# A new order of work around the two attention loops of a three-block forward pass, and six tiles moved from VectorE to GpSimd

## The chip, the cores and the metric

The kernel runs on one core of a Trainium2 chip. The metric is the device time of one execution in microseconds. All arithmetic is float32. TensorE (PE) multiplies each large product in three passes over float32 numbers that are split into a high and a low part.

## The reference

Three blocks follow one another on a token matrix x of 256 x 1024: an "even" mixer (sliding-window attention with sinks beside an attention of three branches), an "odd" mixer, and a second kind of block with stick-breaking attention, convolutions and a gated feed-forward. Cut to what the change touches:

```python
def even_mixer(h, w_in, w_out, ...):            # layer 0
    qa, ka, va, za, qb, kc, vc, ks, vs, kw, vw, gb, zb = split(h @ w_in)
    oa = swa_sink_attention(qa, ka, va, sinks, cos, sin) * silu(za)
    ob = nsa_attention(qb, kc, vc, ks, vs, kw, vw, gb, ...) * silu(zb)
    return concat([oa, ob]) @ w_out
# inside nsa_attention: the compressed branch
    k_cmp, v_cmp = compress_mlp(kc_blocks), compress_mlp(vc_blocks)   # gelu(u @ w1) @ w2
    p_cmp = masked_softmax(q @ k_cmp.T * scale, mask_c)

def odd_mixer(h, w_in, w_out, cos, sin):        # layer 1
    q, k, v, z = split(h @ w_in)                # 16 heads of 64
    return (moba_attention(q, k, v, cos, sin) * silu(z)) @ w_out
# every block starts with a norm, and the first two are modulated and gated by c:
    h = rms_norm(x) * (1 + scale) + shift ;  x = x + gate * mixer(h)  # scale, shift, gate: silu(c) @ w_ada + b_ada
```

With 256 tokens every block selection keeps all blocks, so both attentions are plain causal (or windowed) softmax over at most 256 keys.

## The kernel before

All engines run programs of their own that are written out by hand and meet in semaphores. Each engine's instructions go in the order in which they are written; nothing reorders them.

**Weights.** `piece_table` lists the weight pieces (128 x 2048 float32, 1 MB) in the order in which SyncE fetches them. Most go into RAW, a ring of three; some conditioning pieces (`ada...`) have places of their own (`areas`). A piece for a large product is *split*: ScalarE copies RAW to WH (L1105, `highs(n)` makes all splits below number n), then VectorE subtracts WH from RAW into WL (L1576, `lows(n)`). WH and WL are rings of four, and RAW's slot is free after the subtraction. A high and a low part of the activations lie in HH and HL. So `by_tokens` (24 matmuls of 512 columns) and `by_features` (48 of 256) use L435, L436 and L437 for the three products. Splits 0 to 15 belong to layer 0 (8 and 9 are `za`, 15 the last of `wo0_1`). Layer 1 starts at split 16 (`odd_first`): q1_0, k1_0, v1_0, the first half of z1_0, then q1_1, k1_1 and so on to `wo1_0` and `wo1_1` (32 to 35).

**Attention.** `attention(layer, extra)` is a loop over pairs of heads on PE, ScalarE and VectorE alike, 12 pairs in layer 0 and 8 in layer 1. In step i PE makes the scores of pair i (L598, L605), then what `extra` lists for that step, then weighs the values of pair i-2 (L637, L641) and transposes the probabilities of pair i-1 (`probs_turn`, L517). VectorE takes the peaks (L1710, L1711) of pair i and normalises pair i-1 (L1728, L1737), then its `extra`. ScalarE takes the exponentials of pair i (L1196 to L1199), its `extra`, and copies the transposed probabilities of pair i-1 (L1161). The score banks hold one pair, so the scores of the next wait for the exponentials. `extra` holds the projections, conditioning rows (L535), gates (`gate_half` L1161 and L1182, `gate` L1745), and the splits. A finished pair of heads becomes an HH block (`high_heads`, L1218) and an HL block (`low_heads`, L1762), at steps that `high_step` sets; `output` multiplies them by `wo`.

**Hidden layer.** `hidden` and `hidden_out` on VectorE (L1682 to L1702) with `hidden_tanh` on ScalarE (L1294) are the gelu of the compressed branch, `compressed_scores` (L734) its scores, into two banks.

**Norms.** For norm n and token half t VectorE makes the mean (`stat`, L1586), GpSimd (POOL) raises it to -1/2 (L1084), VectorE scales x into XH (`hat`, L1591), PE transposes XH (`norm_turn`, L517), ScalarE and VectorE evict half each (`evict_norm`), and the HH and HL parts follow.

## Time and profile before

| what | value |
|---|---|
| median of 3 runs | 805.66 us (798.77 to 807.38) |
| profiled execution | 805.66 us, its span 803.8 us |
| mean granted TensorE clock | 0.985 |
| PE busy | 757.8 us (94%) |
| VectorE (DVE) busy | 499.2 us (62%) |
| ScalarE (ACT) busy | 383.3 us (48%) |
| GpSimd (POOL) busy | 28.3 us (4%) |
| HBM traffic | 180 GB/s over the span |

The busy shares are averages over many stages. PE's 94% says that nearly all of the span is its work, and that what another engine does matters only where PE waits for it. The timeline gives for each instruction its start, its duration, and in brackets how long its engine had stood idle and which instruction ended that.

### The profile page before, as it was taken

What the parts mean: (1) busy time and instruction counts of PE and PEld (TensorE: products, weight loads), DVE (VectorE), ACT (ScalarE), POOL (GpSimd) and SP (SyncE); (2) the same over time, 40 slices, a digit from 0 to 9 for tenths busy, and PEclk for the clock granted to TensorE, in tenths of its full rate; (3) what the DMA queues carried; (4) which work ended last, traced back from release to release, by engine and by line L of the source; (5) the groups of instructions that cost most, each with busy time, mean ns of one, the idle gap of its engine ahead of it and who ended that gap; (6) DMA issues with size and microseconds to landing.
All of it is one profiled execution on the core that took longest, in us unless ns stands there. A gap on an engine that the chain in (4) does not pass through costs nothing.

```text
span 803.8 us, 12251 instructions
## 1 busy us (share of the span) xinstructions
PE 757.8 (94%) x5042; PEld 646.3 (80%) x5042; DVE 499.2 (62%) x692; ACT 383.3 (48%) x587; POOL 28.3 (4%) x40
## 2 busy tenths in 40 slices
PE   5789999999899899996999999999999999999998
PEld 2477787467688678674899999999877999999886
DVE  1375777743865664757458999955867554555441
ACT  2463565633444455644463435379536544344320
POOL 3000000100000000002200000000000000000000
PEclk9899999999999999999999999999999999999999
DMA  9983646660547336334264455541535445544611
GB/s 368 368 324 113 254 157 245 258 258 1 209 153 265 117 110 246 106 105 167 103 250 172 158 210 172 196 157 48 197 123 210 151 170 204 210 166 156 242 66 52
DMA packets 21542, 145.46 MB, mean 181 GB/s; under 512 B 2464, under 2 KB 2624, under 8 KB 4976
## 3 DMA queue, kind: packets, MB, share of 16 engines
q1 hardware_dynamic: 20736, 142.32, 47.6%
q0 software_dynamic: 480, 1.32, 0.6%
q8 instruction: 40, 0.66, 0.3%
q10 hardware_dynamic: 272, 1.05, 0.3%
q14 instruction: 14, 0.11, 0.0%
HBM read 143.63 MB, written 1.05 MB: 180 GB/s over the span
## 4 chain that ended last, share of the span: by engine, by line
PE 77%; DVE 10%; ACT 5%; issue 3%; DMA 3%; POOL 1%; DVEq 0%; ACTq 0%; POOLq 0%
PE banks L435 22%; PE banks L436 21%; PE banks L437 21%; DVE WL L1576 5%; PE banks L517 4%; PE banks L535 2%; ACT WH L1105 2%; DMA ROTS<-in_weights_dram 1%; PE banks L598 1%; PE banks L550 1%; PE banks L637 1%; DVE HL L1613 1%; PE banks L605 1%; DMA CST<-in_consts_dram 1%; ACT PROBS L1199 1%
## 5 line engine op out<-in xcount | busy, mean ns | idle before, releaser
L1576 DVE TENSOR_TENSOR WL<-RAW,WH 128x2048 fp32r<-128x2048 f32 x107 | 242.8, 2280 | 81.9 <-ACT WH L1105 81.4
L1105 ACT ACTIVATE WH<-RAW 128x2048 fp32r<-128x2048 f32 x107 | 203.5, 1906 | 96.6 <-PE banks L437 71.2
L435 PE MATMUL banks<-HH,WH 128*128 128x256 f32 x768 | 218.6, 285 | 0.6 <-DVE WL L1576 0.6
L436 PE MATMUL banks<-HL,WH 128*128 128x256 f32 x768 | 217.8, 284 | 0.0
L437 PE MATMUL banks<-HH,WL 128*128 128x256 f32 x768 | 217.8, 284 | 0.0
L435 PE MATMUL banks<-WH,HH 128*128 128x512 f32 (+1 forms) x336 | 135.4, 403 | 16.4 <-DVE HL L1613 6.3
L435 PEld LDWEIGHTS banks<-HH,WH 128*128 128x128 f32 x768 | 148.0, 193 | 1.3 <-DVE WL L1576 1.2
L436 PEld LDWEIGHTS banks<-HL,WH 128*128 128x128 f32 x768 | 148.0, 193 | 0.1
L437 PEld LDWEIGHTS banks<-HH,WL 128*128 128x128 f32 x768 | 147.9, 193 | 0.0
L436 PE MATMUL banks<-WL,HH 128*128 128x512 f32 (+1 forms) x336 | 132.3, 394 | 0.0
L437 PE MATMUL banks<-WH,HL 128*128 128x512 f32 (+1 forms) x336 | 132.0, 393 | 0.0
L435 PEld LDWEIGHTS banks<-WH,HH 128*128 128x128 f32 x336 | 64.3, 191 | 35.1 <-issue 11.2
L437 PEld LDWEIGHTS banks<-WH,HL 128*128 128x128 f32 x336 | 64.2, 191 | 13.4
L436 PEld LDWEIGHTS banks<-WL,HH 128*128 128x128 f32 x336 | 64.2, 191 | 11.6
L1992 DVE SCALAR_TENSOR_TENSOR QT<-HB,COL,QT 128x256 f32<-128x256 f32 x120 | 49.1, 481 | 0.0
L1197 ACT ACTIVATE PROBS<-banks,NM 128x128 f32<-128x128 f32 x40 | 14.7, 366 | 42.7 <-DVE NM L1711 42.7
L435 PE MATMUL banks<-WH,AH 128*128 128x512 f32 x88 | 34.8, 396 | 0.0
L436 PE MATMUL banks<-WL,AH 128*128 128x512 f32 x88 | 34.8, 395 | 0.0
L437 PE MATMUL banks<-WH,AL 128*128 128x512 f32 x88 | 34.8, 395 | 0.0
L1084 POOL TENSOR_TENSOR RS<-MS,HALFNEG 128x1 f32<-128x1 f32 (+1 forms) x16 | 15.6, 978 | 433.4 <-DVE MS L1586 282.7
L1460 ACT ACTIVATE BIG<-banks,GBH 128x256 f32<-128x256 f32 x24 | 10.1, 471 | 34.0 <-PE banks L437 34.0
L1161 ACT ACTIVATE PROBS<-banks 128x384 f32<-128x384 f32 x40 | 17.7, 495 | 17.7 <-PE banks L517 17.5
(263 smaller groups left out, 868.3 us busy)
## 6 DMA issues: line engine op xcount, KB each, us to landing
RAW<-in_weights_dram SPq DMA_DIRECT2D x114, 1024.0 KB, 4.9
BIG<-in_weights_dram SPq DMA_DIRECT2D x6, 1024.0 KB, 7.4
ROTS<-in_weights_dram SPq DMA_DIRECT2D x4, 1024.0 KB, 8.6
PROBS<-in_weights_dram SPq DMA_DIRECT2D x2, 1024.0 KB, 8.1
RAW<-in_weights_dram SPq DMA_DIRECT2D x2, 816.0 KB, 6.3
GATE<-in_weights_dram SPq DMA_DIRECT2D x3, 512.0 KB, 7.8
X<-in_x_dram ACTq DMA_DIRECT2D x1, 1024.0 KB, 5.8
QT<-in_weights_dram SPq DMA_DIRECT2D x1, 1024.0 KB, 13.7
```

Of the source, the lines that this page charges most:

```text
L435: pe.matmul(out_, lhsT=w[0], rhs=x[0], start=start, stop=False, **more)
L436: pe.matmul(out_, lhsT=w[0], rhs=x[1], start=False, stop=False, **more)
L437: return pe.matmul(out_, lhsT=w[1], rhs=x[0], start=False, stop=stop, **more)
L517: mm = pe.transpose(bank[:, j * P:(j + 1) * P], src, ident)
L535: mm = pe.matmul(bank[32 * k:32 * k + 32, :], lhsT=CACT[:, kk:kk + 1].to_broadcast([P, 32]), rhs=raw_block(name, half, k), start=(half == ...
L1084: pool.tensor_tensor(RS[:, n, 0:w], MS[:, n, 0:w], HALFNEG[:, 0:w], ALU.pow).then_inc(rstds, 1)
L1105: do(act.activation(WH[:, s % SPLIT_RING, 0:kb * width], RAW[:, slot[n] % RAW_RING, 0:kb * width], ACT.Copy), high_done)
L1161: ps.drain(act.activation(dst, src, ACT.Copy, scale=scale), use)
L1197: do(act.activation(PR[:, u % 4, 0:P], bank[:, 0:P], ACT.Exp, scale=-1.0, bias=NM[:, u, 0:1], accum_out=DEN[:, u, 0:1]))
L1460: ins = act.activation(GT[:, f, :], bank[:, b * S:(b + 1) * S], ACT.Tanh, scale=0.5, bias=GBH[:, f:f + 1])
L1576: do(dve.tensor_tensor(WL[:, s % SPLIT_RING, w], RAW[:, slot[n] % RAW_RING, w], WH[:, s % SPLIT_RING, w], ALU.subtract), low_done)
L1992: ins = dve.scalar_tensor_tensor(CV[:, b, :], src, wk, CV[:, b, :], ALU.mult, ALU.add)
```

## The change

Line numbers from here on are of the kernel before unless a piece is marked as of the one after, whose lines are some lower. The change has six parts.

1. The order of the pieces in layer 1: ada1_4 now comes before q1_1, ada1_5 between the two halves of v1_1, and v1_1 ahead of the second half of z1_0.
2. PE's steps of the second attention: two conditioning rows, k1_1 and v1_1 move up to steps 0 to 2, the three z1 projections to steps 3 to 5, the gate rows to step 6; step 7 has nothing of its own. The wait for v1_1 joins the others of `second_half`. ScalarE and VectorE follow, with splits 28 to 35 a step or two earlier.
3. `high_step`: heads are copied to HH from step 6 on in both layers. In layer 1 the first four no longer stand ahead of the rest of the step's work.
4. In layer 0 the hidden layer moves ahead of the attention loop, between splits 7 and 8 on both engines; VectorE's split 15 moves from step 7 to step 6.
5. `compressed_scores` makes all scores of the first bank and then all of the second.
6. Six of the eight `hat` tiles (n1, n2, n3) are made by GpSimd.

```diff
-    t += rows("q1_0", "k1_0", "v1_0") + z1[:1] + rows("q1_1", "k1_1") + z1[1:2] + ada(1, 4) + last + z1[2:]
-    t += ada(1, 5) + list(out_[0]) + list(out_[1])
+    t += rows("q1_0", "k1_0", "v1_0") + z1[:1] + ada(1, 4) + rows("q1_1", "k1_1") + last[:1] + ada(1, 5)
+    t += last[1:] + z1[1:] + list(out_[0]) + list(out_[1])
...
-            return max(last_pair(layer, o) + 3, 7) if layer else max(last_pair(layer, o) + 3, 6 + o)
+            return max(last_pair(layer, o) + 3, 6)
...
-                banks = [ps.open(pe, "proj", f"cmp.{half}") for half in range(2)]
-                for t in range(NT):
-                    for j in range(B_HEADS // 2):
-                        a = (t * (B_HEADS // 2) + j) * NC
-                        for half, bank in enumerate(banks):
-                            r = slice(HD * half, HD * half + HD)
+                for half in range(2):
+                    bank = ps.open(pe, "proj", f"cmp.{half}")
+                    r = slice(HD * half, HD * half + HD)
+                    for t in range(NT):
+                        for j in range(B_HEADS // 2):
+                            a = (t * (B_HEADS // 2) + j) * NC
                             mm = pe.matmul(bank[:, a:a + NC], lhsT=QT[r, 4 + j, t * P:(t + 1) * P],
                                            rhs=KCT[r, j // 2, :], start=True, stop=True)
...
+                          3: [lambda: by_features("z1_0", 1)], 4: [lambda: by_features("z1_1", 0)],
+                          5: [lambda: by_features("z1_1", 1)], 6: [lambda: gate_rows(1)],
+                          8: [lambda: half_tokens("wo1_0", 0, 0, use="y1.0.0", heads=KB)],
...
                 pool.tensor_tensor(RS[:, n, 0:w], MS[:, n, 0:w], HALFNEG[:, 0:w], ALU.pow).then_inc(rstds, 1)
+                if name[:2] in ("n1", "n2", "n3"):
+                    pool.wait_ge(rstds, n + 1)
+                    t = int(name[-1])
+                    pool.tensor_scalar(XH[:, t, :], X[:, t, :], RS[:, n, 0:1], None, ALU.mult).then_inc(x_hat, 1)
...
             head_turn("qa", 1)
-            highs(9)
+            highs(8)
...
+            hidden_tanh(0)
+            hidden_tanh(1)
+            highs(9)
...
             rotate("qa", 1)
+            lows(8)
+            hidden(0)
+            hidden_out(0)
+            hidden(1)
+            hidden_out(1)
             lows(9)
...
-                    ahead = KB // 2 if layer == 1 else 0
-                    for o in range(ahead):
-                        if high_step(layer, o) + 1 == i - a:
-                            low_heads(layer, o)
                     for what in extra.get(i - a, ()):
                         what()
-                    for o in range(ahead, KB):
+                    for o in range(KB):
                         if min(high_step(layer, o) + 1, b - a + 3) == i - a:
                             low_heads(layer, o)
...
-                          5: [lambda: row_in(0, 5)], 6: [lambda: gate(3)], 7: [lambda: row_in(1, 0), lambda: lows(16)],
+                          5: [lambda: row_in(0, 5)], 6: [lambda: gate(3), lambda: lows(16)], 7: [lambda: row_in(1, 0)],
...
             stat("n1", 0)
-            hat("n1", 0)
             lows(odd_first + 1)
```

VectorE just ahead of the first attention and in its step 0, before (WL rows are splits, V rows the hidden layer, NM rows the peaks):

```order
L1576 TENSOR_TENSOR WL<-RAW,WH 128x2048 x2
L1710 TENSOR_REDUCE NM<-banks 128x2
L1711 TENSOR_REDUCE NM<-banks 128x2
L1715 TENSOR_TENSOR NM<-NM,NSINK 128x4
L1682 COPY V<-banks 128x60
L1684 TENSOR_TENSOR V<-V 128x60
```

The same place after:

```order
L1576 TENSOR_TENSOR WL<-RAW,WH 128x2048
L1682 COPY V<-banks 128x60
L1684 TENSOR_TENSOR V<-V 128x60
...
L1702 COPY V<-V 128x8x15 x2
L1576 TENSOR_TENSOR WL<-RAW,WH 128x2048
L1710 TENSOR_REDUCE NM<-banks 128x2
```

The 13 rows of the hidden layer moved in between the two splits and ahead of the peaks.

VectorE at the end of step 6 and in step 7 of the first attention, before (ZS<-ZT is a gate, DEN and PROBS the normalisation, BIG a conditioning row):

```order
L1745 SCALAR_TENSOR_TENSOR ZS<-ZT,ZS 128x512
L1710 TENSOR_REDUCE NM<-banks 128x2
L1711 TENSOR_REDUCE NM<-banks 128x2
L1728 RECIPROCAL DEN<-DEN 128x4
L1732 TENSOR_TENSOR DEN<-DEN,G 128x4
L1737 TENSOR_TENSOR PROBS<-PROBS,DEN 128x2x128
L1737 TENSOR_TENSOR PROBS<-PROBS,DEN 128x2x256
L1599 TENSOR_TENSOR BIG<-BIG,banks 128x512
L1576 TENSOR_TENSOR WL<-RAW,WH 128x2048
```

The same place after:

```order
L1745 SCALAR_TENSOR_TENSOR ZS<-ZT,ZS 128x512
L1576 TENSOR_TENSOR WL<-RAW,WH 128x2048
L1710 TENSOR_REDUCE NM<-banks 128x2
L1711 TENSOR_REDUCE NM<-banks 128x2
L1728 RECIPROCAL DEN<-DEN 128x4
L1732 TENSOR_TENSOR DEN<-DEN,G 128x4
L1737 TENSOR_TENSOR PROBS<-PROBS,DEN 128x2x128
```

The split moved from behind the normalisation to ahead of the peaks.

PE from step 6 to the output projection of the second attention, after; before, a `by_features` of 48 matmuls stood in step 6 and another one with a conditioning row in step 7 between the L605 and L637 rows, and the gate rows (L566) in step 8:

```order
L605 MATMUL banks<-MASK 128x2x128 x2
L566 MATMUL banks<-BIG,QUADS 128x512 x2
L637 MATMUL banks<-PROBS,V 64x256 x2
L641 MATMUL banks<-PROBS,V 64x128 x2
L517 MATMUL banks<-CST,PROBS 128x128 x6
L598 MATMUL banks<-KT,QT 128x128 x2
L598 MATMUL banks<-KT,QT 128x256 x2
L605 MATMUL banks<-MASK 128x2x128 x2
L637 MATMUL banks<-PROBS,V 64x256 x2
L641 MATMUL banks<-PROBS,V 64x128 x2
L517 MATMUL banks<-CST,PROBS 128x128 x6
L435 MATMUL banks<-WH,HH 128x512
```

VectorE in step 7 of the second attention and behind it, after; before, the four HL blocks stood ahead of this split:

```order
L1737 TENSOR_TENSOR PROBS<-PROBS,DEN 128x2x256
L1758 TENSOR_TENSOR ZS<-banks,ZS 128x256
L1576 TENSOR_TENSOR WL<-RAW,WH 128x2048
L1762 TENSOR_TENSOR HL<-ZS,HH 128x256 x4
L1728 RECIPROCAL DEN<-DEN 128x4
```

The long rows left steps 6 and 7 on PE, while each of VectorE's steps 4 to 7 still has a split.

## Rows read from the trace of the kernel before

**Rows 1.** Busy time per engine, granted clock (PEclk) and DMA of three stretches.

```profile
280.00:290.00 10.00, 8.16 (x54) 7.43 (x55) 7.99 (x15) 6.48 (x20) 0.00 (x0) 0.83 0.31 107
319.61:322.42 2.81, 2.81 (x25) 1.99 (x25) 0.69 (x1) 2.61 (x3) 0.00 (x0) 1.00 0.09 38
331.63:333.51 1.88, 1.88 (x6) 0.58 (x4) 1.79 (x5) 1.88 (x4) 0.00 (x0) 1.00 0.00 0
```

**Rows 2.** Timeline of DVE, PE and ACT, start of the first attention: start, duration.

```profile
78.86 2.29 DVE L1576 TENSOR_TENSOR WL<-RAW,WH 128x2048 fp32r<-128x2048 f32 x1 [4.96 <-ACT WH L1105]
82.68 2.29 DVE L1576 TENSOR_TENSOR WL<-RAW,WH 128x2048 fp32r<-128x2048 f32 x1 [1.53 <-ACT WH L1105]
...
88.71 0.22 DVE L1682 COPY V<-banks 128x60 f32<-128x60 f32 x1
...
90.26 0.36 DVE L1702 COPY V<-V 128x120 f32<-128x120 f32 x2
...
85.03 0.39 PE L435 MATMUL banks<-HH,WH 128*128 128x256 f32 x1 [0.59 <-DVE WL L1576]
...
99.94 0.44 PE L517 MATMUL banks<-CST,PROBS 128*128 128x128 f32 x2 [1.16 <-ACT QT L1161]
...
89.71 0.25 ACT L1294 ACTIVATE V<-V 128x60 f32<-128x60 f32 x1 [1.35 <-DVE V L1688]
```

**Rows 3.** Timeline of PE: the compressed scores, and eight matmuls of like size.

```profile
120.12 1.96 PE L734 MATMUL banks<-V,QT 64*128 64x15 f32 x32 [1.65 <-ACT ZS L1161]
...
76.23 0.97 PE L702 MATMUL banks<-CST,GATE 128*128 128x30 f32 x8
```

**Rows 4.** Timeline of ACT, PE and DVE, steps 6 to 10 of the first attention.

```profile
146.41 1.94 ACT L1105 ACTIVATE WH<-RAW 128x2048 fp32r<-128x2048 f32 x1
...
150.13 0.84 PE L517 MATMUL banks<-CST,PROBS 128*128 128x128 f32 x6
...
150.50 2.28 DVE L1576 TENSOR_TENSOR WL<-RAW,WH 128x2048 fp32r<-128x2048 f32 x1
...
160.07 1.06 PE L535 MATMUL banks<-RAW,CACT 128*32 128x512 f32 x8 [1.22 <-DMA RAW<-in_weights_dram]
...
166.52 1.06 PE L535 MATMUL banks<-ROTS,CACT 128*32 128x512 f32 x8 [1.34 <-DMA ROTS<-in_weights_dram]
```

**Rows 5.** Timeline of POOL, DVE and PE around the norms.

```profile
144.16 2.66 POOL L1070 MEMSET BIG<- 128x3072 f32 x1 [102.20 <-PE banks L566]
...
366.28 2.53 POOL L1084 TENSOR_TENSOR RS<-MS,HALFNEG 128x1 f32<-128x1 f32 x1 [9.46 <-DVE MS L1586]
372.68 0.55 POOL L1084 TENSOR_TENSOR RS<-MS,HALFNEG 128x1 f32<-128x1 f32 x1 [3.87 <-DVE MS L1586]
...
366.12 2.28 DVE L1576 TENSOR_TENSOR WL<-RAW,WH 128x2048 fp32r<-128x2048 f32 x1
...
211.38 0.75 DVE L1591 TENSOR_SCALAR KT<-X,RS 128x1024 f32<-128x1024 f32 x1 [0.66 <-POOL RS L1084]
...
214.56 0.71 PE L517 MATMUL banks<-CST,KT 128*128 128x128 f32 x5
```

**Rows 6.** Timeline of PE, DVE and ACT in the second attention.

```profile
281.36 0.52 PE L517 MATMUL banks<-CST,PROBS 128*128 128x128 f32 x3 [2.13 <-DVE PROBS L1737]
...
335.08 0.50 PE L435 MATMUL banks<-WH,HH 128*128 128x512 f32 x1 [1.56 <-ACT GATE L1161]
...
315.71 0.42 DVE L1710 TENSOR_REDUCE NM<-banks 128x2 f32<-128x256 f32 x1
...
316.84 1.03 DVE L1737 TENSOR_TENSOR PROBS<-PROBS,DEN 128x256 f32<-128x256 f32 x2
...
318.26 0.21 ACT L1199 ACTIVATION_READ_ACCUMULATOR PROBS<-banks,NM 128x1 f32 x1
...
320.94 1.90 ACT L1105 ACTIVATE WH<-RAW 128x2048 fp32r<-128x2048 f32 x1
...
334.43 1.09 ACT L1161 ACTIVATE GATE<-banks 128x512 f32<-128x512 f32 x2
```

More of the change, by code:

```diff
@@ L650, in second_half @@
             def second_half():
-                for use in ("q1_1.0.T", "q1_1.1.T", "k1_1.0.T", "k1_1.1.T"):
+                for use in ("q1_1.0.T", "q1_1.1.T", "k1_1.0.T", "k1_1.1.T", "v1_1.0", "v1_1.1"):
                     ps.wait_drained(pe, use)
@@ L662, in attention @@
                         what()
-                    if layer == 1 and i - 2 - a == KB // 2:
-                        for t in range(NT):
-                            ps.wait_drained(pe, f"v1_1.{t}")
                     if a <= i - 2 < b:
@@ L726, in compressed_scores @@
                 ps.wait_drained(pe, "qb.1.T")
-                banks = [ps.open(pe, "proj", f"cmp.{half}") for half in range(2)]
-                for t in range(NT):
-                    for j in range(B_HEADS // 2):
-                        a = (t * (B_HEADS // 2) + j) * NC
-                        for half, bank in enumerate(banks):
-                            r = slice(HD * half, HD * half + HD)
+                for half in range(2):
[4 more added lines that the diff above has]
+                            a = (t * (B_HEADS // 2) + j) * NC
                             mm = pe.matmul(bank[:, a:a + NC], lhsT=QT[r, 4 + j, t * P:(t + 1) * P],
                                            rhs=KCT[r, j // 2, :], start=True, stop=True)
-                            if (t, j) == (NT - 1, B_HEADS // 2 - 1):
-                                ps.fill(mm, f"cmp.{half}")
+                    ps.fill(mm, f"cmp.{half}")
             def compressed_turn():
@@ L819, in _ @@
                 ps.wait_drained(pe, use)
[L821 removed]
+            attention(1, {0: [lambda: by_tokens("q1_1", 0), lambda: conditioning_row(1, 4, "out"),
+                              lambda: by_tokens("q1_1", 1)],
                           1: [lambda: head_turn("q1_1", 0), lambda: by_tokens("k1_1", 0),
[L823 to L829 removed]
+                              lambda: head_turn("q1_1", 1), lambda: by_tokens("k1_1", 1)],
+                          2: [lambda: head_turn("k1_1", 0), lambda: by_tokens("v1_1", 0),
+                              lambda: conditioning_row(1, 5, "out"),
+                              lambda: head_turn("k1_1", 1), lambda: by_tokens("v1_1", 1)],
+                          3: [lambda: by_features("z1_0", 1)], 4: [lambda: by_features("z1_1", 0)],
+                          5: [lambda: by_features("z1_1", 1)], 6: [lambda: gate_rows(1)],
+                          8: [lambda: half_tokens("wo1_0", 0, 0, use="y1.0.0", heads=KB)],
                           9: [lambda: half_tokens("wo1_1", 0, 0, use="y1.0.1", heads=KB)]})
@@ L1226, in attention @@
                         what()
-                    ahead = KB // 2 if layer == 1 else 0
-                    for o in range(ahead):
-                        if high_step(layer, o) == i - a:
-                            high_heads(layer, o)
                     if a <= i - 1 < b:
                         probs_copy(i - 1)
-                    for o in range(ahead, KB):
+                    for o in range(KB):
                         if high_step(layer, o) == i - a:
@@ L1306, in compressed_exp @@
                 do(act.activation(CE[:, :, :, :], CE[:, :, :, :], ACT.Exp, scale=SCALE), cmp_exp)
[L1308 removed]
+            attention(0, {0: [lambda: highs(10)],
                           1: [lambda: gate_half("za.0", 0), lambda: head_turn("qb", 0), lambda: highs(11)],
@@ L1772, in attention @@
                         heads_out(layer, i - 3)
-                    ahead = KB // 2 if layer == 1 else 0
-                    for o in range(ahead):
-                        if high_step(layer, o) + 1 == i - a:
-                            low_heads(layer, o)
                     for what in extra.get(i - a, ()):
                         what()
-                    for o in range(ahead, KB):
+                    for o in range(KB):
                         if min(high_step(layer, o) + 1, b - a + 3) == i - a:
@@ L1884, in compressed_probs @@
                                      CM[:, 3, :, :].unsqueeze(3).to_broadcast([P, NT, B_HEADS, NC]), ALU.mult), cmp_probs)
-            attention(0, {0: [lambda: hidden(0), lambda: hidden_out(0), lambda: hidden(1), lambda: hidden_out(1),
-                              lambda: rotate("qb", 0), lambda: lows(10)],
+            attention(0, {0: [lambda: rotate("qb", 0), lambda: lows(10)],
                           1: [lambda: gate(0), lambda: rotate("qb", 1), lambda: lows(11)], 2: [lambda: lows(13)],
```

46 lines of the change are left out of this document (15 added, 31 removed).

## The prediction

> **What bounds the kernel now.** I read the page first: TensorE (PE) works 757.8 us of the 803.8 us span (the table above), so time is made or lost only where PE stands still or runs at a lower clock. Then I listed PE's idle times and read, at those inside the stages that the diff touches, the timeline of all engines. An idle time in brackets behind a row is the engine's wait, and the name in it what ended it. The profiled execution took 805.66 us, 1.9 us more than its span, and is itself the median of the three runs (798.77 to 807.38), so I count from 805.66. The idle times that the change can reach are 0.59 and 1.16 us at the start of the first attention [rows 2], 1.65 us ahead of the compressed scores [rows 3], 1.22 and 1.34 us on weight transfers [rows 4], and 2.13 and 1.56 us in the second attention [rows 6]. That is 9.6 us, and about all that could be won there, beside the lower clock that follows some of them [rows 1]. The reader is to see a second thing in these rows: PE waits little because something long (a projection of some 6 us) stands in most steps of the attention loop, behind which ScalarE and VectorE finish the softmax and split the next weight piece.
>
> **Part A, the hidden layer ahead of the attention.** Now split 8 (the first half of za) is a ScalarE copy (1.9 us) and a VectorE subtraction from 82.68 to 84.97; PE wants it at 84.44 and starts at 85.03 [rows 2]. After the change the hidden layer stands between splits 7 and 8 on both engines. It starts when split 7 is done, 78.86 + 2.29 = 81.15. One of its two halves takes from 88.71 to 90.62, copies included, with the tanh inside at 89.71 [rows 2]; the other has no copies, 1.55 us. So the second tanh ends near 84.0 and the last copy near 84.7. ScalarE copies split 8 from 84.0 to 86.0, VectorE subtracts to 88.3, and PE starts near 88.4: +3.4 us. What comes back: the turn of the probabilities that waited 1.16 us for ScalarE's eviction of QT [rows 2] finds ScalarE ahead of PE; the eviction still needs PE's own turn, about 0.6 us with its hand-over, so I give back 0.7 of the 1.16. Sum **+2.7 us**.
>
> **Part B, compressed scores half by half.** The first half no longer waits for the bank that ScalarE empties, so it runs inside the 1.65 us. But the 32 matmuls now take 1.96 us, 61 ns each, with the two halves of the rows in turn [rows 3]. Matmuls of like size that all use the same rows take 0.97 us for 8, 121 ns each [rows 3]. If the 61 ns stay, the part wins 1.0 us; at 121 ns it takes from 118.5 to 122.4 against 122.08 now, +0.3. I take the nearest row, **+0.3 us**, and keep both ends.
>
> **Part C, split 15 one step earlier in the first attention.** ScalarE's copy for it is from 146.41 to 148.35 in both kernels. VectorE's subtraction (2.28 us) stands at 150.50 now, behind the softmax of the step; it moves ahead of it. So it runs to 150.65, and the peaks and the normalisation behind it take 2.1 us (315.71 to 316.84 + 1.03 [rows 6]) and 0.2 for the gate, to 152.95. PE asks for them at 150.13 [rows 4]: +2.8 us. Against it, RAW's ring slot of split 15 is free 2.1 us earlier and PE comes 2.8 later, so the transfers behind it have landed, and both transfer waits, 1.22 + 1.34 = 2.56, go. The four HH copies that move into one ScalarE step (high_step) and the four HL ones hide behind the next two conditioning rows. Sum **+0.3 us**.
>
> **Part D, the six normalised tiles on GpSimd.** VectorE needs 0.75 us for one [rows 5]. The trace has no such operation on GpSimd. From below: it fills 3072 columns in 2.66 us, so 1024 columns cost 0.9. From above: its one-column power takes 0.55 us [rows 5] where VectorE's small rows take 0.2 [rows 2], so three times 0.75, 2.2 us, and 2.8 if a split holds it up as well. I take 1.2, near the fill, since the power's cost is mostly fixed. At n1_1 and n2_1 the transposes come right behind the tile: 0.1 + 0.4 us late; at the other four PE is busy or the transpose half that it shares with ScalarE does not end sooner: 0. VectorE's free 0.75 us buys nothing, as it waits for those same transposes. Sum **+0.5 us**; with 0.9 us a tile it is 0, with 2.8 us a tile about +7.5 (1.65, 1.7, 1.3, 1.95 and 1.0 at five of the six, the slack of 2.4 at the last).
>
> One row speaks against this part. The power started at 366.28 took 2.53 us where the same instruction takes 0.55, and VectorE's split ran beside it from 366.12 to 368.40 [rows 5]. After the change the split comes right behind the statistic at n1_1 too, so its power ends 2.0 us later; PE's transposes there are due at 214.56, 2.4 us after the tile's end now [rows 5], which is why I count only 0.1. The Trainium skill (SBUF — State Buffer, "Who interferes with whom") states this as a lock: a VectorE instruction with two SBUF inputs and a GpSimd one that reads SBUF exclude each other, and the second waits for the whole of the first. By that rule the new tiles can also hold VectorE's splits up, at n1_0 and n3_0; without it part D would be 0.1 us cheaper at my 1.2 us a tile, so the sum hardly hangs on it. The trace agrees with the rule at this one place.
>
> **Part E, the second attention in a new order.** Nine projections and two conditioning rows fill the steps. Before, the last of them stands in step 7, now in step 5; steps 6 and 7 keep the weighing (0.8 us), the turn (0.8) and the scores (1.2), together 2.81 at full clock, and in step 6 the gate rows, 1.88 [rows 1]. What goes: 2.13 + 1.56 = 3.7 us of waits [rows 6], some 0.8 of small ones beside the first (the window behind it is busy for 8.16 us of 10 [rows 1], which leaves 0.5 beyond the long wait, and I allow 0.3 more), and the lower clock behind it (0.83 over 10 us [rows 1]), 1.7. So **-6.2 us**. What comes, counted from the end of the last projection, Z. ScalarE evicts, takes the tanh and copies a split: 3.2 us (319.61 [rows 1] to 322.84 [rows 6]); VectorE subtracts to Z + 5.5 and has peaks and probabilities at Z + 7.65. PE has 5.5 us of work in that time (0.8 + 0.8 + 1.2 + 1.9 + 0.8): 2.2 us idle. ScalarE's exponentials for the next pair end 0.6 us behind VectorE's probabilities (318.47 against 317.87 [rows 6]), at Z + 8.3, then it copies the next split to Z + 10.2 and the turned probabilities to Z + 11.05; PE waits 1.4 for these. VectorE subtracts to Z + 12.5, peaks and probabilities to Z + 14.6: PE waits 2.75. In step 7 ScalarE has exponentials, two gate evictions (1.1 [rows 6]) and the split's copy, to Z + 18.25; VectorE subtracts to Z + 20.55 and only then makes the HL tiles, because low_heads now stands behind the split. The output projection needs the first of them and PE was ready at Z + 15.4: 5.5 us idle. That is 2.2 + 1.4 + 2.75 + 5.5 = 11.85 us. Sum **+5.65 us**. The wait for v1_1's evictions, now asked before step 4's scores, finds them done since step 3. The moved transfers (ada1_4 and ada1_5 ahead of q1_1 and v1_1) cost nothing: their places are free when SyncE comes to them, and the split that each one passes is asked for a whole projection later.
>
> **The clock.** Behind the idle time that ends at 281.36 [rows 6] the clock over 10 us was 0.83 [rows 1], so 2.4 GHz for most of them and 1.2 GHz for the rest, which costs 1.7 us. I expect it once behind part A (4.0 us idle) and once behind part E, and no longer behind the 1.65 us of part B: **+1.7 us**.
>
> **Sum:** 2.7 + 0.3 + 0.3 + 0.5 + 5.65 + 1.7 = 11.15, and 805.66 + 11.15 = **816.8 us**.
>
> **The rivals.**
> (1) The short steps cost nothing. That needs the splits of steps 5 to 7 to be off the softmax's path: then VectorE reaches each normalisation before PE does, and part E is the -6.2 alone, with no clock lost: 816.8 - 11.85 - 1.7 = 803.3. For it: the new order brings v1_1's copies and splits earlier, and VectorE is only 62% busy over the span. Against it: its queue is in order and each split stands ahead of the peaks. It decides from 5.5 us per step, below which PE never waits.
> (2) On the other side, below 1%: as (1), and split 8 is not held up either, because VectorE has 4.96 us free ahead of split 7 [rows 2] and the hidden layer would fit there. That takes the 3.4 us off, and the clock lost there: 803.3 - 3.4 - 1.7 = 798.2. It fails if the layer is in line behind split 7, as the order shows.
> (3) A tile on GpSimd costs 2.8 us: 816.8 + 7.0 = 824.
> (4) The idle times of part E are there, but those of part C and A overlap with waits I did not see, and the clock does not fall: 816.8 - 1.7 - 3 = 812.
>
> **How the numbers follow.** My forecast 0.45, (1) 0.18, (2) 0.09, (3) 0.10, (4) 0.18. The range takes in (4), (1) and the bounds of B, and reaches up to most of (3): 803 to 823. Against 805.66, 1% is 8.1 us, about what a measurement of this kernel can tell from no change: slower means above 813.7. Slower: the forecast's most, 0.41, all of (3) and a third of (4), 0.57; faster by over 1%: 0.07; within 1%: 0.36.
>
> **What the profile after would show.** A: the first split behind the hidden layer ends near 88.3 and PE's first za matmul waits some 4 us. B: L731 x32 over 3.9 us (wrong if 2). C: an idle time of 2.8 us in PE's turn near 153 of the old count, and no wait on RAW or ROTS in the two conditioning rows behind it. D: a TENSOR_SCALAR on POOL of 0.9 to 2.8 us, six times, and a power of 2.5 us at n1_1. E: no wait until step 5, then some 2, 1.4, 2.8 and 5.5 us in PE. I am wrong above all if ScalarE or VectorE work ahead further than I traced, or if the clock behaves otherwise after the new gaps.

## The result, and the profile after

The changed kernel takes 826.7 us in the median of 4 runs (822.4 to 827.5), the kernel before 803.0 us (4 runs, 798.8 to 807.4): a ratio of **1.029**, 95% interval 1.023 to 1.035, so 18 to 28 us slower. I had forecast 816.8 us and a range up to 823. The direction was right, the size was not. The profiled execution of the changed kernel took 822.86 us (span 821.1, granted clock 0.973), which is 17.2 more than that of before.

The page splits these 17.2 us. Here is the head of section 1 of the page after:

```profile
span 821.1 us, 12251 instructions
PE 763.4 (93%) x5042; PEld 651.3 (79%) x5042; DVE 495.6 (60%) x686; ACT 384.3 (47%) x587; POOL 47.2 (6%) x46
```

PE's busy time rose from 757.8 to 763.4 us, though it executes the same matmuls, and its idle time (span minus busy) from 46.0 to 57.7 us. So 11.7 us are waits, and 5.6 us are matmuls that took longer (1.6 of them in part B below). POOL's busy time rose by 18.9 us.

**Part A.** Timeline of PE and VectorE, the first za matmul, the split ahead of it, and the turn that waited 1.16 us in [rows 2]:

```profile
86.66 0.39 PE L435 MATMUL banks<-HH,WH 128*128 128x256 f32 x1 [3.83 <-DVE WL L1576]
...
84.32 2.29 DVE L1576 TENSOR_TENSOR WL<-RAW,WH 128x2048 fp32r<-128x2048 f32 x1 [1.18 <-ACT WH L1106]
...
102.27 0.55 PE L517 MATMUL banks<-CST,PROBS 128*128 128x128 f32 x3 [0.36 <-ACT QT L1162]
```

The wait of 0.59 us became 3.83 and the one of 1.16 became 0.36: +2.4 us of idle time.

**Part B.** The compressed scores no longer wait. Timeline of PE, one row with 31 of the 32 matmuls:

```profile
120.73 3.47 PE L731 MATMUL banks<-V,QT 64*128 64x15 f32 x31
```

That is 112 ns each, against 61 ns in [rows 3]. The wait of 1.65 us turned into work, 1.6 us of it.

**Part C.** Timeline of PE, the turn in step 6 and the conditioning rows behind it, which waited 1.22 and 1.34 us in [rows 4]:

```profile
155.39 1.51 PE L517 MATMUL banks<-CST,PROBS 128*128 128x128 f32 x6 [2.93 <-DVE PROBS L1737]
...
164.29 1.92 PE L535 MATMUL banks<-RAW,CACT 128*32 128x512 f32 x16
...
169.93 1.04 PE L535 MATMUL banks<-ROTS,CACT 128*32 128x512 f32 x8
```

Both waits on transfers are gone, and one of 2.93 us has come.

**Part D.** Timeline of POOL at n1_1 and in the norms of the second token half, and of PE at n2_0 and n2_1:

```profile
212.71 2.54 POOL L1081 TENSOR_TENSOR RS<-MS,HALFNEG 128x1 f32<-128x1 f32 x1 [11.03 <-DVE MS L1586]
215.35 2.85 POOL L1085 TENSOR_SCALAR KT<-X,RS 128x1024 f32<-128x1024 f32 x1
...
386.41 2.85 POOL L1085 TENSOR_SCALAR KT<-X,RS 128x1024 f32<-128x1024 f32 x1
...
371.36 0.63 PE L517 MATMUL banks<-CST,KT 128*128 128x128 f32 x4 [2.84 <-POOL KT L1085]
...
389.40 0.88 PE L517 MATMUL banks<-CST,KT 128*128 128x128 f32 x3 [4.39 <-POOL KT L1085]
```

A tile takes 2.85 us at each of the six places, against VectorE's 0.75 [rows 5]. No VectorE instruction runs beside the one at 215.35, so the length is its own. PE waits for POOL 1.1, 1.7, 2.8, 4.4, 0.5 and 1.2 us; before, it waited for VectorE's tile at n2_0 and n2_1 only, 0.7 and 2.3 us. At n1_1 the power ahead of the tile took 2.54 us, where it took 0.54 before, and a split now runs beside it: 2.0 us more, which is above PE's whole wait of 1.7 us there.

**Part E.** Timeline of PE in steps 5 to 8 of the second attention:

```profile
330.83 0.85 PE L517 MATMUL banks<-CST,PROBS 128*128 128x128 f32 x6 [2.29 <-DVE PROBS L1737]
...
334.00 0.65 PE L637 MATMUL banks<-PROBS,V 128*64 128x256 f32 x4 [1.03 <-ACT PROBS L1162]
...
337.64 1.51 PE L517 MATMUL banks<-CST,PROBS 128*128 128x128 f32 x6 [2.77 <-DVE PROBS L1737]
...
343.68 0.77 PE L435 MATMUL banks<-WH,HH 128*128 128x512 f32 x1 [4.53 <-DVE HL L1762]
```

Four waits, 10.6 us, stand where no projection is left. The two of [rows 6] are gone.

**The clock.** Busy time per engine, then PEclk, by windows of 10 us:

```profile
80.00:90.00 10.00, 6.17 (x30) 5.36 (x29) 7.99 (x21) 4.54 (x14) 0.00 (x0) 0.85 0.81 318
120.00:130.00 10.00, 10.00 (x75) 7.50 (x77) 6.72 (x12) 5.78 (x16) 0.00 (x0) 0.83 0.04 16
150.00:160.00 10.00, 7.07 (x52) 3.65 (x48) 7.30 (x14) 5.33 (x17) 0.00 (x0) 0.83 0.54 212
330.00:340.00 10.00, 4.52 (x30) 3.17 (x30) 6.46 (x11) 8.69 (x25) 0.00 (x0) 0.81 0.56 203
340.00:350.00 10.00, 6.32 (x18) 4.42 (x20) 5.50 (x10) 1.94 (x4) 0.00 (x0) 0.51 0.30 107
380.00:390.00 10.00, 5.61 (x25) 4.40 (x25) 5.10 (x4) 1.15 (x2) 6.03 (x6) 0.87 0.87 315
390.00:400.00 10.00, 7.64 (x24) 6.06 (x23) 4.64 (x11) 3.26 (x8) 3.15 (x4) 0.67 0.06 20
```

0.51 is nearly the lower level, 1.2 of 2.4 GHz, for a whole 10 us: the turn at 337.64 takes 1.51 us for six transposes where the one at 330.83 took 0.85. Not all of these windows are new: the kernel before has 0.83 too from 120 to 130, behind the compressed scores, and from 380 to 390, behind the tile of n2_1. I had counted four times 1.7 us: lost behind parts A and E, won back behind part B and behind the old wait of 2.13 us [rows 6]. The last is won back, the windows from 280 to 300 are at 1.00.

### The profile page after: what moved, and what is told of

Its sections match the earlier page's. It is cut to its first block, busy times and chain, and to the rows that moved or that the text cites. A ratio compares the mean times of both kernels' runs of the same rounds, so it can differ in the third digit from the quotient of the medians.

```text
span 821.1 us, 12251 instructions
## 1 busy us (share of the span) xinstructions
PE 763.4 (93%) x5042; PEld 651.3 (79%) x5042; DVE 495.6 (60%) x686; ACT 384.3 (47%) x587; POOL 47.2 (6%) x46
## 4 chain that ended last, share of the span: by engine, by line
PE 80%; DVE 8%; ACT 4%; issue 4%; POOL 3%; DMA 1%; POOLq 0%; DVEq 0%; ACTq 0%
PE banks L435 22%; PE banks L437 21%; PE banks L436 21%; PE banks L517 4%; DVE WL L1576 3%; PE banks L535 3%; PE banks L598 2%; POOL KT L1085 2%; ACT WH L1106 2%; PE banks L637 1%; POOL RS L1081 1%; PE banks L550 1%; PE banks L605 1%; DMA CST<-in_consts_dram 1%; DVE HL L1613 1%
## 5 line engine op out<-in xcount | busy, mean ns | idle before, releaser
L435 PE MATMUL banks<-WH,HH 128*128 128x512 f32 (+1 forms) x336 | 137.5, 409 | 15.8 <-DVE HL L1613 4.8
L1081 POOL TENSOR_TENSOR RS<-MS,HALFNEG 128x1 f32<-128x1 f32 (+1 forms) x16 | 17.7, 1106 | 430.3 <-DVE MS L1586 279.3
L517 PE MATMUL banks<-CST,PROBS 128*128 128x128 f32 x120 | 20.1, 310 | 8.3 <-DVE PROBS L1737 8.0
```

Source lines behind the costliest of these rows:

```text
L435: pe.matmul(out_, lhsT=w[0], rhs=x[0], start=start, stop=False, **more)
L517: mm = pe.transpose(bank[:, j * P:(j + 1) * P], src, ident)
L1081: pool.tensor_tensor(RS[:, n, 0:w], MS[:, n, 0:w], HALFNEG[:, 0:w], ALU.pow).then_inc(rstds, 1)
```

## The experiments

Each ratio is to the kernel before, run on the same chip, with its 95% interval. A difference between two ratios is known to some 0.3%, 2 to 3 us.

### Each part by itself

**Part D alone** (`hats_alone`), as the edit of GpSimd's loop and the six `hat` calls shown in the change.

> The kernel before with part D alone: the six normalised tiles are made by GpSimd, everything else is as before. Theory 1 (the tile itself is slow on GpSimd, 2.85 us wherever it stands, also where VectorE is idle): six TENSOR_SCALAR rows of 2.85 us on POOL and PE waits of about 1.1, 1.7, 2.8, 4.4, 0.5 and 1.2 us for POOL, of which the kernel before has 0.7 and 2.3 already: 7 to 8 us slower than before (ratio 1.009 to 1.010), clock losses included. Theory 2 (my forecast's term: a tile costs about 1.2 us): ratio 1.000 to 1.001. Theory 3 (the 2.85 us come from the splits that the new orders put beside the tile, not from the tile): some of the six rows take about 1 us and the ratio stays below 1.005.

Measured: **1.0184** (1.0159 to 1.0210), 818.2 against 803.3 us: 14.8 us, twice what Theory 1 expected, and Theories 2 and 3 are out. All tiles but the last take 2.85 us. The profiled execution (815.69 us, the fastest of the five) is only 10.0 us above that of before: PE's idle time on the page is 52.9 us, 6.9 more, and its busy time 761.0 us, 3.2 more. So 4.8 of the 14.8 us are in the medians and not in this pair of profiles. The last tile is a surprise. Timeline of POOL and VectorE at n3_1:

```profile
620.41 5.00 POOL L1088 TENSOR_SCALAR KT<-X,RS 128x1024 f32<-128x1024 f32 x1
...
620.48 2.29 DVE L1580 TENSOR_TENSOR WL<-RAW,WH 128x2048 fp32r<-128x2048 f32 x1 [0.82 <-ACT WH L1109]
```

**Part E alone** (`order_alone`).

> The kernel before with part E alone: the new order of pieces and steps around the second attention on PE, ScalarE, VectorE and SyncE, with the heads' copies of layer 1 from step 6 on. Theory 1 (the waits of the short steps 5 to 7 and the lower clock behind them cost what the trace of the changed kernel shows there): PE idle times of about 2.3, 1.0, 2.8 and 4.5 us between the last z1 projection and the output projection, granted clock near 0.5 in the 10 us behind them, 7.5 us slower in all (ratio 1.008 to 1.011). Theory 2 (the parts disturb one another, and the order alone keeps its gain at the head turn of the second attention without the loss): the ratio is below 1.002 and the idle times of steps 5 to 7 are shorter.

Measured: **1.0099** (1.0072 to 1.0126), 8.0 us. The four waits are 2.29, 1.03, 2.77 and 4.53 us, as in the changed kernel, and the granted clock is 0.51 from 333 to 343. Theory 1 holds.

**Part A alone** (`hidden_alone`).

> The kernel before with part A alone: the hidden layer of the compressed branch stands between splits 7 and 8 on ScalarE and VectorE, ahead of the first attention. Theory 1 (the first za matmul waits 3.8 us for split 8, and the projection behind that wait runs partly at the lower clock, 7.5 us in place of 6.0): about 4 us slower (ratio 1.004 to 1.006). Theory 2 (my forecast's term without a clock loss): 2.7 us slower, ratio 1.003 to 1.004. If the wait is hidden when the other parts are gone: 1.000.

Measured: **1.0034** (1.0010 to 1.0059), 2.7 us, with a wait of 3.84 us at 86.76. The interval (0.8 to 4.7 us) does not tell 2.7 from 4 us. It does exclude that the wait is hidden.

**Part C alone** (`split15_alone`).

> The kernel before with part C alone: VectorE's split 15 stands in step 6 ahead of the peaks, and the heads of layer 0 are copied from step 6 on. Theory 1 (the new wait of 2.9 us for the probabilities buys away the two transfer waits of 1.2 and 1.3 us and little is left): ratio 0.999 to 1.001. Rival (the transfer waits were gone in the changed kernel for another reason, such as part A's later start): both transfer waits stay and the new wait of 2.9 us comes on top, ratio 1.003 to 1.005.

Measured: 1.0024 (1.0002 to 1.0046), 1.9 us, between the two. In the trace both transfer waits are gone and the wait of 2.93 us is there, so the rival is out. The window from 150 to 160 has a granted clock of 0.83, which is 1.7 us that neither my forecast nor Theory 1 had counted.

**Part B alone** (`scores_alone`).

> The kernel before with part B alone: the compressed scores of the first bank, then those of the second. Theory 1 (matmuls of one half of the rows cost 112 to 121 ns each where alternating halves cost 61): the group of 32 takes 3.6 us in place of 1.96, begins earlier than it did by the wait of 1.65 us that its first half no longer has, and the kernel is the same within 0.2%. Rival (the 3.6 us in the changed kernel were the lower clock, not the order of the rows): the group takes some 2 us and the kernel gains 1 to 1.7 us.

Measured: 0.9995 (0.9973 to 1.0017). The group runs from 118.47 to 122.07, 3.6 us, at a granted clock of 1.00:

```profile
118.00:122.00 4.00, 4.00 (x38) 3.84 (x36) 1.83 (x4) 3.91 (x12) 0.00 (x0) 1.00 0.05 20
```

So the order of the rows makes the price, not the clock.

### The changed kernel without part D

`hats_back` is the changed kernel with the six `hat` calls back on VectorE.

> The changed kernel with part D undone: the six normalised tiles are made by VectorE again, parts A, B, C and E stay. Theory 1 (the parts add up, and part D is the largest of them, 14.8 us alone): the ratio falls from 1.029 to 1.010 to 1.014, about the sum of what the other parts cost alone (order 8.0, hidden layer 2.7, split 15 1.9, together 12.6 us, 1.016) or a little less. Theory 2 (my forecast's sum, in which part D is 0.5 us and the rest 10.6): the ratio would stay above 1.025, because another part must then have cost more than it did alone.

Measured: **1.0129** (1.0094 to 1.0165). Taking part D away gives back 0.016, nearly the 0.0184 that it costs alone. And my forecast's other terms, 11.15 - 0.5 = 10.65 us, are a ratio of 1.013: their sum was right. Theory 2 is out.

### Why part D costs more than its waits

`hats_filled` is part D alone with work for PE in the waits:

```
             bank = ps.open(pe, kind, use)
+            for _ in range(FILL.get(use, 0)):
+                pe.transpose(bank[:, 0:P], ident, ident)
```

> The kernel before with part D alone, and in PE's wait for each of the six GpSimd tiles small matmuls are put that turn the identity matrix (128x128 each, 6, 11, 19, 31, 3 and 10 of them, at some 0.13 us each) into the bank that the real transposes then overwrite; the tiles still end when they ended. The run with part D alone cost 14.8 us by the medians, while PE's idle times grew by 6.9 us only. Theory 1 (the rest is TensorE's clock, which is lower behind the idle times): with PE at work in them the idle sum is about 7 us shorter than in the run with part D alone, the time in which PE can do its own work stays, but the lower clock behind the waits for n2_0, n2_1 and n3_1 is gone, and the kernel takes 5 to 8 us less than 818 us: 810 to 813 us. Theory 2 (the rest is not clock, or the clock falls whatever PE does there): 817 to 819 us.

Measured: 1.0125 (1.0089 to 1.0161), 0.6% or 4.7 us less than part D alone, with some 1 to 8 us left by the intervals; PE's idle time on the page is 45.1 us, 7.8 less; at 815.1 us it ended 2 us above the forecast, as the runs of before beside it did (805.6). Windows of part D alone at n2_0, n2_1 and n3_1:

```profile
355.00:365.00 10.00, 7.16 (x30) 5.60 (x29) 4.67 (x11) 4.91 (x8) 3.40 (x2) 0.83 0.28 107
370.00:380.00 10.00, 5.58 (x27) 4.61 (x25) 4.57 (x7) 1.15 (x2) 5.04 (x6) 0.85 0.81 308
380.00:390.00 10.00, 8.00 (x23) 6.04 (x22) 4.79 (x11) 3.26 (x8) 3.32 (x2) 0.67 0.02 8
620.00:630.00 10.00, 6.72 (x28) 5.32 (x27) 4.71 (x7) 3.50 (x8) 5.31 (x2) 0.83 0.59 211
```

The same windows with the waits filled:

```profile
355.00:365.00 10.00, 9.01 (x53) 7.36 (x53) 5.96 (x11) 5.84 (x10) 3.40 (x2) 1.00 0.29 105
370.00:380.00 10.00, 9.11 (x61) 8.01 (x60) 5.10 (x8) 1.58 (x4) 5.25 (x6) 1.00 0.79 308
380.00:390.00 10.00, 6.26 (x20) 4.66 (x20) 4.47 (x10) 2.84 (x7) 3.32 (x2) 0.74 0.04 15
620.00:630.00 10.00, 7.97 (x45) 6.69 (x44) 4.71 (x7) 3.84 (x8) 5.53 (x2) 1.00 0.60 211
```

The tiles are no earlier (2.85 us, the last 5.00), only PE no longer stands still, and the clock stays at 2.4 GHz in three of the four windows. In the one from 380 to 390 it does not (0.74): there PE waits 3.7 us once more, for nothing that the profile names, where with part D alone it waited 2.0. So the clock behind its waits is a share of part D's 14.8 us, about a third by the medians.

`tile_widths` times the tile's operation alone, on a spare buffer:

```
+ pool.memset(TW[:, :], 1.0)
+ for c in (512, 256, 128, 64, 512): pool.tensor_scalar(TW[:, 0:c], TW[:, 0:c], RS[:, n, 0:1], None, ALU.mult)
```

> The kernel before, and seven operations on GpSimd alone, off everybody's path, right after the power of n1_1: the tile's operation (TENSOR_SCALAR, a float32 tile times a column) on 512, 256, 128, 64 and 512 columns, then a copy and a product of two tiles of 256 columns. The kernel's time should not move (within 0.5%). Theory 1 (the 2.85 us of a tile of 1024 columns are so much for each column, 2.7 ns): 1.4 to 1.5 us for 512, 0.7 to 0.8 for 256, 0.2 to 0.3 for 64. Theory 2 (a start-up of some 2 us that each instruction of this kind pays, as the power pays 0.55 for one column): over 2 us for every width. Theory 3 (a split of VectorE beside it makes it slow): the same operation takes clearly less when no split runs beside it.

Measured: ratio 0.9992 (0.9959 to 1.0025), so the kernel's time did not move. Timeline of POOL, and of VectorE beside the first 512 columns and beside the 64 (the row at 215.23 holds the 256 and the 128 columns together, the one at 216.25 the 128 alone):

```profile
211.15 3.99 POOL L1098 TENSOR_SCALAR TW<-TW,RS 128x512 f32<-128x512 f32 x1
...
215.23 1.62 POOL L1098 TENSOR_SCALAR TW<-TW,RS 128x256 f32<-128x256 f32 x2
...
216.25 0.60 POOL L1098 TENSOR_SCALAR TW<-TW,RS 128x128 f32<-128x128 f32 x1
...
216.95 1.37 POOL L1098 TENSOR_SCALAR TW<-TW,RS 128x64 f32<-128x64 f32 x1
...
218.41 1.57 POOL L1098 TENSOR_SCALAR TW<-TW,RS 128x512 f32<-128x512 f32 x1
...
211.51 2.27 DVE L1592 TENSOR_TENSOR WL<-RAW,WH 128x2048 fp32r<-128x2048 f32 x1
...
216.80 1.29 DVE L1629 TENSOR_TENSOR HL<-ROTS,HH 128x512 fp32r<-128x512 f32 x2 [1.13 <-ACT HH L1168]
```

128 columns take 0.60 us, 256 some 0.9, 512 take 1.57, 1024 take 2.85: 2.5 ns for each column, with a fixed 0.3 us. Theory 1 is right that the columns set the length, though for 256 and 512 its numbers were up to 0.2 us too low, and Theory 2 is out. Theory 3 is true of some: the first 512 columns ran beside a split and took 3.99 us, 2.4 more than the second time. The 64 columns took 1.37 us in place of 0.2 to 0.3, with VectorE's subtractions of two SBUF tiles beside them for 1.1 us. The copy of 256 columns took 0.49 us and the product of two tiles of 256 columns 0.61, less than the 0.9 of a tile times a column. Whether six tiles made as a product of two tiles would cost less was not tried.

`hats_apart` takes that hold-up away at the one tile that it lengthened:

```
             stat_merged(1)
+            dve.wait_ge(x_hat, 8)
             lows(first_split("fi1") + 2)
```

> Part D alone, and VectorE does not begin the split beside the tile of n3_1 before that tile is done (it waits for it). With part D alone that tile took 5.00 us, where the other five took 2.85, and a split began 0.07 us behind it; 512 columns of the same operation alone took 1.57 us at one time and 3.99 us at another, with a split beside it. Theory 1 (the two engines exclude each other: a GpSimd tile that starts together with a split is held up for the split's 2.3 us): the tile takes 2.85 us, PE's wait for it falls from 3.3 to about 1.2 us, and the kernel gains 1 to 4 us on part D alone (ratio 1.0184), the clock behind the wait included: 1.014 to 1.017. Rival (the 5.00 us have another reason): the tile stays near 5 us and the split comes later, 1.019 to 1.021.

Measured: **1.0131** (1.0109 to 1.0154), 4.3 us less than part D alone, a little more than I expected (the two intervals leave some 2 to 7 us). The tile takes 2.85 us, and the rival is out. PE's wait for it fell from 3.28 to 1.14 us, but the split now ends later, and PE waits 1.22 us for that. Timeline of POOL, VectorE and PE:

```profile
621.21 2.85 POOL L1088 TENSOR_SCALAR KT<-X,RS 128x1024 f32<-128x1024 f32 x1
...
624.09 2.29 DVE L1580 TENSOR_TENSOR WL<-RAW,WH 128x2048 fp32r<-128x2048 f32 x1 [3.63 <-POOL KT L1088]
...
626.49 0.76 PE L435 MATMUL banks<-WH,HH 128*128 128x512 f32 x1 [1.22 <-DVE WL L1580]
```

The two waits together are 0.9 us shorter than the one was, the clock from 620 to 630 is 0.83 in both kernels, and the two profiled executions have the same span, 813.9 us. So the hold-up itself is shown, but the 4.3 us of the medians are not explained by it.

`power_first` does the like in the kernel before:

```
             stat("nf", 1)
+            closing_norm(1)
             lows(mix_first + 3)
-            closing_norm(1)
-            lows(mix_first + 4)
             stat("n2", 1)
             hat("n2", 1)
+            lows(mix_first + 4)
```

> The kernel before, but on VectorE the closing norm of the second token half and the mean and tile of n2_1 stand each ahead of the split that they followed; no step is added. Theory 1 (the exclusion holds in the kernel before too: the power that took 2.53 us takes 0.55 with no split beside it): the power's row shortens by 2.0 us, PE waits some 1.4 us for the split that now comes later, and no longer 2.3 us for the tile, 0.6 to 0.9 us faster in all. Rival (the power takes 2.5 us there anyway): its row stays and the kernel is 1 to 2 us slower.

Measured: 0.9998 (0.9971 to 1.0024); a gain of under 1 us can't be told from this. The trace answers. Timeline of POOL and PE:

```profile
360.78 0.55 POOL L1084 TENSOR_TENSOR RS<-MS,HALFNEG 128x1 f32<-128x1 f32 x1 [9.46 <-DVE MS L1586]
...
368.01 1.03 PE L517 MATMUL banks<-CST,KT 128*128 128x128 f32 x8
```

The power takes 0.55 us instead of 2.53 [rows 5], PE waits 1.5 us for the later split, and the turn at 368.01 no longer waits (2.3 us before).

### Part E taken apart

`heads_first` is part E alone with VectorE's first four HL blocks ahead of the split, as before:

```
+                    ahead = KB // 2 if layer == 1 else 0
+                    for o in range(ahead):
+                        if high_step(layer, o) + 1 == i - a:
+                            low_heads(layer, o)
                     for what in extra.get(i - a, ()):
                         what()
```

> Part E alone, but VectorE makes the first four HL blocks of the second attention ahead of the last split again, as the kernel before did. Theory 1 (the last and longest idle time, 4.5 us, is the split that stands ahead of them): it becomes some 2.2 us, and the kernel gains 2.3 us, and up to 3.3 with the clock behind it, on the run with part E alone: 807.5 to 808.5 us. Rival (the output projection then waits for something else, such as ScalarE's eviction of the gate rows or the split itself): the idle time stays above 4 us and the time near 811.

Measured: **1.0016** (0.9985 to 1.0047), 6.7 us less than part E alone, twice what I expected, though the two intervals leave some 3 to 10 us. The wait did not shrink to 2.2 us, it went. Timeline of VectorE and PE:

```profile
334.83 1.42 DVE L1755 TENSOR_TENSOR HL<-ZS,HH 128x256 fp32r<-128x256 f32 x4
337.80 2.29 DVE L1569 TENSOR_TENSOR WL<-RAW,WH 128x2048 fp32r<-128x2048 f32 x1 [1.55 <-ACT WH L1103]
...
335.70 0.78 PE L435 MATMUL banks<-WH,HH 128*128 128x512 f32 x1
```

The split itself waits for ScalarE's copy, and the blocks that stood behind it waited for that copy too. The other three waits are as before (2.29, 1.03 and 2.77 us). So in part E this one order, blocks behind a split that nobody needed yet, is 4.5 us of wait and some of the clock; the changed kernel has the same wait of 4.53 us.

`order_spread` keeps a projection in each step and moves only what is short. Here are PE's steps; the pieces, ScalarE and VectorE follow:

```
-  2: [by_tokens("k1_1", 1), head_turn("k1_1", 0)],
+  2: [by_tokens("k1_1", 1), head_turn("k1_1", 0), conditioning_row(1, 4, "out")],
-  4: [conditioning_row(1, 4), by_tokens("v1_1", 0)],
+  4: [by_tokens("v1_1", 0)],
-  5: [by_tokens("v1_1", 1)], 6: [by_features("z1_1", 0)],
+  5: [by_tokens("v1_1", 1), conditioning_row(1, 5)], 6: [by_features("z1_1", 0)],
-  7: [by_features("z1_1", 1), conditioning_row(1, 5)],
+  7: [by_features("z1_1", 1), gate_rows(1)],
```

> The kernel before with only the useful half of part E: conditioning row 4 of layer 1 moves to step 2 of the second attention, where PE waits 2.1 us for the probabilities, row 5 to step 5, and the gate rows to step 7 behind the last z1 projection; each step keeps its projection. Theory 1 (what costs in part E is that steps 6 and 7 have no projection): the idle times of 2.13 and 1.56 us go and none comes in steps 3 to 7, 3.5 us less than the kernel before, 5.2 with the clock behind the first: 798 to 800 us. Rival (moving rows or the pieces they need brings waits of its own, for instance on a transfer): 803 us or more, with a new idle time on DMA in PE or ScalarE.

Measured: **0.9937** (0.9909 to 0.9965), 5.1 us faster than the kernel before. The first wait of [rows 6] is 0.28 us and the window's clock 1.00, the second is 0.81 us, and no new one has come:

```profile
282.51 0.52 PE L517 MATMUL banks<-CST,PROBS 128*128 128x128 f32 x3 [0.28 <-DVE PROBS L1738]
...
332.02 0.47 PE L435 MATMUL banks<-WH,HH 128*128 128x512 f32 x1 [0.81 <-DVE HL L1763]
...
280.00:290.00 10.00, 9.24 (x81) 7.01 (x74) 9.05 (x17) 5.62 (x17) 0.00 (x0) 1.00 0.83 319
```

### Towards a faster kernel

`split_early` swaps two of VectorE's instructions in the first attention:

```
-  7: [lambda: row_in(1, 0), lambda: lows(16)],
+  7: [lambda: lows(16), lambda: row_in(1, 0)],
```

> The kernel before, but in step 7 of the first attention VectorE makes split 15 ahead of its addition of conditioning row 0, still behind the normalisation. Theory 1 (the two waits on transfers, 1.2 and 1.3 us, come from the ring slot that this split frees): each is shorter by the addition's 0.7 us at the most, the wait of 2.9 us that part C brought does not appear, and the kernel is 0.5 to 1.4 us faster, hardly to be told in the time but to be seen in the trace. Rival (the transfers are late for another reason): both waits stay at 1.2 to 1.4 us.

Measured: 0.9968 (0.9941 to 0.9995), 2.6 us at the middle and hardly beyond its interval. The first transfer wait is 0.69 us in place of 1.22, the second is gone, and no new one has come: 1.9 us less, above the 0.7 us that I had allowed to each.

`best` is `order_spread` and `split_early` together.

> The kernel before with two edits that were each measured as faster: the conditioning rows and the gate rows of layer 1 moved as in the run with the order spread (ratio 0.9937), and split 15 ahead of VectorE's addition of the conditioning row in step 7 (0.9968). If they add up, since they lie in different attention loops: 0.990 to 0.992. If the second was chance: 0.993 to 0.995.

Measured: **0.9933** (0.9911 to 0.9955), 800.2 against 804.7 us: faster than both kernels, but not told apart from `order_spread` alone. This is what I expected if the second gain was chance, and the trace speaks for it in part: the first transfer wait is 0.60 us, but the second is there again:

```profile
164.16 1.06 PE L535 MATMUL banks<-ROTS,CACT 128*32 128x512 f32 x8 [1.26 <-DMA ROTS<-in_weights_dram]
```

`best_filled` adds matmuls in two waits.

> The same two edits, and small matmuls (the identity turned) where PE waits before the first projection (20 in the idle time of 3.4 us) and for the tile of n2_1 (15 in the idle time of 2.2 us), as in the run with the filled waits of part D. Theory 1 (the lower clock at 20 to 30 us and at 370 to 385 us follows from these idle times): 2 to 5 us faster than without them, ratio 0.984 to 0.989, and both stretches at a higher granted clock. Rival (at the start the clock is low for another reason, and the matmuls only stand in the way): 0.990 to 0.993.

Measured: 0.9930 (0.9906 to 0.9954), no gain. In the profiled executions the clock from 20 to 30 us rose from 0.66 to 1.00 and the work at 50 us came 1.6 us sooner, but between 110 and 130 us it was 0.83 where `best` had 0.91, which gave 1.7 us back. The window from 370 to 380, behind the filled wait for n2_1, was at 0.72 against 0.69. So Theory 1 is right about the clock at the start, where it doesn't pay, and wrong about n2_1, where PE waits 3.7 us once more in both kernels. Why the clock falls lower from 110 to 130 is open.

## Why the prediction was wrong

- **Part D is the step that failed.** I wrote "I take 1.2, near the fill" for a tile on GpSimd, between 0.9 and 2.8 us; it is 2.85. The fill of [rows 5] only writes and takes no operand, and was the wrong neighbour; the upper bound, three times VectorE plus a hold-up, came out for the wrong reason, since the length is the tile's own. The term was +0.5 us, and part D alone measured 14.8. With 2.8 us a tile I had about +7.5 us; PE's idle time grew by 6.9 with part D alone, and this already holds the last tile's hold-up (2.15 us), which I had not priced. The rest is in no term of mine: 3.2 us of slower matmuls in the profiled pair, and 4.8 us that only the medians show. The filled waits say that some of it is the clock; how much is open. The Trainium skill (GPSIMD Engine Reference, "3.1 Elementwise — side-by-side cycle accounting") has VectorE at about one cycle an element and GpSimd at about 2.6, the latter for an addition of two tiles. For this operation, which has one tile as its input, the trace has 0.75 against 2.85 us, a factor of 3.8 in time.
- **The clock term was too small.** I counted two losses of 1.7 us that come and two that go. The four waits of part E brought 0.81 and then 0.51 over 20 us, part A 0.85, part C 0.83, and part D 0.87 and 0.67 where before one window had 0.83. Part B gave nothing back in the changed kernel: the window from 120 to 130 has 0.83 before and after. PE's busy time rose by 5.6 us in the profiled pair, of which part B's matmuls are 1.6, so the clock is some 4 us, as far as one pair of profiles tells.
- **The waits of parts A, B, C and E were right, their sum partly by luck.** Idle time of 4.0 us forecast in A, 3.8 measured; 0.7 given back, 0.8 measured. B: matmuls of 121 ns forecast, 112 measured, no wait. C: 2.8 against 2.93, both transfer waits gone. E: 2.2, 1.4, 2.75 and 5.5 against 2.29, 1.03, 2.77 and 4.53. Together 10.65 us forecast with the clock term, 1.0129 measured without part D. But the parts alone measured 2.7 us for A, where I had 2.7 and 1.7 for the clock, and 1.9 for C, where I had 0.3: two misses that cancel, though the intervals have room for both forecasts.
- **The rivals.** (1), that the short steps cost nothing, is out by the four waits, (2) by the wait of 3.83 us for split 8, and (4) because the waits of A and C are both there and the clock falls. Rival (3) was the right mechanism with 824 us, yet below the median.
- **The rest is scatter.** The profiled pair differs by 17.2 us, the medians by 23.7: the execution profiled before was 2.6 us above its median and that of after 3.9 below. The scatter goes with the clock: of the 23 runs of the kernel before that were taken beside `hats_apart`, the eight with a mean granted clock of 0.980 took 806.5 to 808.1 us, and the others, with 0.983 to 0.989, took 801.4 to 805.8.

## What to carry to other kernels

Before moving a tile to an idle engine, look for a row of the same kind of instruction there; a fill says nothing of an operation that reads. An idle time of PE costs itself, and here some of the clock behind it (11.7 us of new waits came with some 4 us of slower matmuls). So look at where PE waits before you look at busy shares: give each step of a pipelined loop its long product and put short work into the known wait (`order_spread`), rather than running the long work early and leaving the short steps bare. On an engine whose instructions run in the order written, nothing that someone waits for should stand behind a split that nobody needs yet.

## What the runs showed of the hardware

- GpSimd's multiplication of a float32 tile by a column costs 0.3 us and 2.5 ns for each column of 128 partitions, also with VectorE idle (0.60 us for 128 columns, 1.57 for 512, 2.85 for 1024). A product of two tiles of 256 columns took 0.61 us, where 256 columns times a column took 0.9.
- A GpSimd instruction that starts within 0.4 us of the start of a VectorE split can be held up by about the split's 2.3 us: the power 0.55 or 2.54 us, 512 columns 1.57 or 3.99, a tile 2.85 or 5.00. The Trainium skill (SBUF — State Buffer, "Who interferes with whom") has this as an exclusive lock of whole instructions. The traces agree at these places, but not at all places. In the changed kernel a tile and a split overlap for 1.7 us and neither is longer for it:

```profile
198.82 2.85 POOL L1085 TENSOR_SCALAR KT<-X,RS 128x1024 f32<-128x1024 f32 x1
...
199.95 2.29 DVE L1576 TENSOR_TENSOR WL<-RAW,WH 128x2048 fp32r<-128x2048 f32 x1 [1.88 <-ACT WH L1106]
```

At n3_1, where part D alone had the 5.00 us, it is the split that is longer, by 0.9 us, though the tile starts 0.07 us ahead of it in both kernels (what decides is open):

```profile
631.36 2.85 POOL L1085 TENSOR_SCALAR KT<-X,RS 128x1024 f32<-128x1024 f32 x1
...
631.43 3.18 DVE L1576 TENSOR_TENSOR WL<-RAW,WH 128x2048 fp32r<-128x2048 f32 x1 [0.82 <-ACT WH L1106]
```

- Small matmuls (64 x 15) on one half of the rows take 112 ns each, with the halves in turn 61 ns, both at a granted clock of 1.00.
- Filling a wait with transposes kept the clock at 2.4 GHz in the window around it at four places (from 0.83, 0.85, 0.83 and 0.66 to 1.00), but not where a wait of 3.7 us followed (0.67 to 0.74, and 0.69 to 0.72), and it did not always shorten the kernel.
